# A hybrid decoder trunk on eight cores: where low ranks are normalised, where decay tiles are built, how the state's bf16 copy is made, and the shape of the rope table's work

### What does this kernel compute?

```python
def hybrid_layer(x, cos, sin, ...):
    h = rmsnorm(x, norm_g)
    (a_h, a_b, a_c, a_z, s_z, s_x, s_b, s_c, s_dt,
     c_qa, c_kv, c_kr, c_z) = split(h @ w_in)          # 256x4, 384, 384, 256, 256, 6, 256, 128, 32, 384 columns
    y_a = a_b * conv3(a_c * a_h) * silu(a_z)            # A: gated short convolution
    # B: Mamba-2 SSD, 6 heads of 64, 2 groups, state 128, chunks of 128
    #    xbc = silu(conv4(cat(s_x, s_b, s_c)) + b); then, chunk by chunk:
    #    scores = (C B^T) * exp(segsum(dt*a)); y = scores @ xd + exp(cs) * (C @ state)
    #    state  = state * exp(sum dt*a) + B^T (decay * xd)
    #    y_b = rmsnorm_per_group((y + x*D) * silu(s_z))
    # C: latent attention
    q = rmsnorm(c_qa, q_norm_g) @ w_qb                  # rank 256 -> 6 heads x (64 + 32)
    kv = rmsnorm(c_kv, kv_norm_g) @ w_kvb               # rank 128 -> 6 heads x (64 + 64)
    q_rope, k_rope = apply_rope(q_rope, cos, sin), apply_rope(c_kr, cos, sin)
    y_c = causal_attention(q_nope, q_rope, k_nope, k_rope, v) * silu(c_z)
    return x + cat(y_a, y_b, y_c) @ w_out

ang = positions * inv_freq        # cos and sin of it make the rope table
for l in range(2): x = hybrid_layer(x, ...)
return rmsnorm(x, final_norm_g)
```

### What was edited?

Five things change. ScalarE no longer copies the ranks out of PSUM: it squares them from PSUM, and VectorE normalises them from PSUM; a block's rope key is projected ahead of its kv rank, and TensorE waits for VectorE's norms instead of ScalarE's copies before it uses a bank again. The first score and decay tiles move from between the low ranks and attention's gate tiles to places among these, with another order of banks, and the first ten value tiles come two gate tiles later. In the scan VectorE writes `Sb` by an addition of `Sf` and PSUM instead of a cast of the new `Sf`, ahead of the addition that writes `Sf`, so both wait for the old state's readers; GpSimd's decay waits for the second addition. The rope table's arguments are made on 128 partitions of 1024 elements, loaded by two transfers, and two sines put the halves in place.

```diff
--- before.py
+++ after.py
@@ -167,10 +167,10 @@
         CTb = xT[:, 12288:14336].bitcast(BF16)
         BTb = xT[:, 14336:16384].bitcast(BF16)
         MC = layout(("rope", F32, S_LEN), ("qan", BF16, 2 * S_LEN), ("kvn", BF16, S_LEN), ("KT", BF16, S_LEN),
-                    ("qar", F32, 1024), ("kvr", F32, 512), ("c", F32, 512), ("d", F32, 512),
+                    ("-", F32, 1536), ("c", F32, 512), ("d", F32, 512),
                     ("sq0", BF16, 512), ("sq1", BF16, 512), ("sq2", BF16, 512), ("e", F32, 512), ("g", F32, 512))
         AST = yT[:, 4 * S_LEN:8 * S_LEN].bitcast(F32)
-        RP = {"d": yT[:, 2 * S_LEN:4 * S_LEN].bitcast(F32), "i": yT[:, 4 * S_LEN:6 * S_LEN].bitcast(F32)}
+        RP = {"d": yT[:, 2 * S_LEN:3 * S_LEN].bitcast(F32), "t": yT[:, 3 * S_LEN:4 * S_LEN].bitcast(F32)}
         MC2 = layout(("o", F32, 256), ("ytok", BF16, 16 * 128), off=3 * S_LEN)
         MC2["V"] = layout(("V", BF16, 6 * 396), off=MY["@xd0"])["V"]
         NACC = layout(("acc", F32, 512), off=10664)["acc"]
@@ -321,7 +321,7 @@
 
         def czb(i):
 
-            return (3, 7, 5, 1, 0, 2)[i % 6] if i < 12 else (7, 3, 5, 2)[i - 12]
+            return (5, 2, 3, 7, 6, 1, 0, 5, 2, 3, 1, 0, 7, 5, 2, 3)[i]
 
         czb_of = [czb(i) for i in range(16)]
         czb_free = [max([j for j in range(i) if czb_of[j] == czb_of[i]], default=None) for i in range(16)]
@@ -563,7 +563,7 @@
                                         rhs=XDD(c)[:, g * 192:(g + 1) * 192], start=True, stop=True)
                     ins.then_inc(*ssd_mm.did(l, c, "S"))
                     if c >= 1:
-                        on.wait_ge(*y_dve.at(l, c - 1, "Sb"))
+                        on.wait_ge(*y_dve.at(l, c - 1, "y1" if c >= 2 else "Sb"))
                         if c == 1:
                             on.wait_ge(*cz_act.at(l, 14))
                         for g in range(2):
@@ -586,6 +586,7 @@
 
                 for c in range(16):
                     if c == 0:
+                        on.wait_ge(*cz_act.at(l, 11))
                         decays(l, 2)
                     chunk(c)
                     if 1 <= c < 14:
@@ -613,7 +614,7 @@
                         on.wait_ge(*bk_ok.at(l, 15))
                         on.wait_ge(*dt_dve.at(l, "r"))
                     if tb >= 2:
-                        on.wait_ge(*c_act.at(l, tb - 2, "q1"))
+                        on.wait_ge(*c_dve.at(l, tb - 2, "q1"))
                     proj(q[0], s, 0, 128, tb).then_inc(*c_mm.did(l, tb, 0))
                     proj(q[1], s, 128, 128, tb).then_inc(*c_mm.did(l, tb, 1))
                     if tb == 0:
@@ -624,35 +625,34 @@
                         pe.matmul(ps[7][0:96, 192:320], lhsT=SM["la"], rhs=tri_f, start=True, stop=True).then_inc(*cs_mm.did(l))
                         on.wait_ge(*z_act.at(l, 15))
                     else:
-                        on.wait_ge(*c_act.at(l, tb - 1, "kv"))
-                    proj(3, s, 256, 128, tb).then_inc(*c_mm.did(l, tb, 2))
-                    if tb >= 1:
                         on.wait_ge(*c_dve.at(l, tb - 1, "e"))
                     proj(5, s, 384, 64, tb).then_inc(*c_mm.did(l, tb, 3))
                     if tb >= 1:
-                        on.wait_ge(*cn_act.at(l, tb - 1, "kvln"))
+                        on.wait_ge(*c_dve.at(l, tb - 1, "kv"))
+                    proj(3, s, 256, 128, tb).then_inc(*c_mm.did(l, tb, 2))
                     for kc in range(2):
                         on.wait_ge(*c_act.at(l, tb, "sq%d" % kc))
                         ins = pe.matmul(ps[2][:, :], lhsT=ones_b, rhs=MC["sq%d" % kc], start=kc == 0, stop=kc == 1)
                     ins.then_inc(*cn_mm.did(l, tb, "q"))
                     on.wait_ge(*c_act.at(l, tb, "sq2"))
                     pe.matmul(ps[4][:, :], lhsT=ones_b, rhs=MC["sq2"], start=True, stop=True).then_inc(*cn_mm.did(l, tb, "kv"))
-                on.wait_ge(*rows_ok.at(l))
-                on.wait_ge(*c_act.at(l, 2, "q1"))
-                decays(l, 0)
-                on.wait_ge(*cn_act.at(l, 3, "kvln"))
-                group_scores(l, 0)
                 on.wait_ge(*load_ring[CW].at(l, "C1"))
                 on.wait_ge(*load_small.at(l))
                 for i in range(16):
                     if i == 0:
-                        on.wait_ge(*c_act.at(l, 3, "kv"))
+                        on.wait_ge(*c_dve.at(l, 3, "e"))
                     if i == 1:
-                        on.wait_ge(*c_act.at(l, 3, "q1"))
+                        on.wait_ge(*cn_act.at(l, 3, "qln"))
                     if i == 2:
-                        on.wait_ge(*c_dve.at(l, 3, "e"))
+                        on.wait_ge(*cn_act.at(l, 3, "kvln"))
+                        group_scores(l, 0)
+                        on.wait_ge(*c_dve.at(l, 3, "kv"))
                     if i == 3:
+                        on.wait_ge(*rows_ok.at(l))
+                        decays(l, 0)
+                    if i == 4:
                         decays(l, 1)
+                    if i == 5:
                         on.wait_ge(*dl_ok.at(l, 1))
                     if czb_free[i] is not None:
                         on.wait_ge(*cz_act.at(l, czb_free[i]))
@@ -660,14 +660,14 @@
                         ins = pe.matmul(ps[czb_of[i]][:, 0:384], lhsT=XN(i // 4, kc, (i % 4) * 128, 128),
                                         rhs=W(CW, kc, 0, 384), start=kc == 0, stop=kc == 7)
                     ins.then_inc(*cz_mm.did(l, i))
-                    if 2 <= i < 12:
-                        kt = i - 2
+                    if 4 <= i < 14:
+                        kt = i - 4
                         on.wait_ge(*(v_dve.at(l, kt - 1) if kt else mt_ok.at(l, 0)))
                         on.wait_ge(*c_dve.at(l, 3, "kv"))
                         pe.matmul(ps[4][:, 0:384], lhsT=kvn[:, kt * 128:(kt + 1) * 128], rhs=wkv[:, :], start=True,
                                   stop=True).then_inc(*v_mm.did(l, kt))
                     if i == 9:
-                        on.wait_ge(*c_dve.at(l, 3, "kv"))
+                        on.wait_ge(*cz_act.at(l, 4))
                     if i >= 10:
                         prep(l, preps[i - 10])
 
@@ -940,20 +940,14 @@
                 dt_stage(l)
                 for tb in range(NTB):
                     q = (0, 1) if tb % 2 == 0 else (6, 7)
+                    for kc in range(2):
+                        on.wait_ge(*c_mm.at(l, tb, kc))
+                        act.activation(out=MC["sq%d" % kc], in_=ps[q[kc]][:, :],
+                                       func=AF.Square).then_inc(*c_act.did(l, tb, "sq%d" % kc))
+                    on.wait_ge(*c_mm.at(l, tb, 2))
+                    act.activation(out=MC["sq2"], in_=ps[3][:, :], func=AF.Square).then_inc(*c_act.did(l, tb, "sq2"))
                     if tb >= 1:
                         on.wait_ge(*c_dve.at(l, tb - 1, "kv"))
-                        on.wait_ge(*cn_mm.at(l, tb - 1, "kv"))
-                    for kc in range(2):
-                        on.wait_ge(*c_mm.at(l, tb, kc))
-                        act.activation(out=MC["qar"][:, kc * 512:(kc + 1) * 512], in_=ps[q[kc]][:, :],
-                                       func=AF.Copy).then_inc(*c_act.did(l, tb, "q%d" % kc))
-                        on.wait_ge(*c_act.at(l, tb, "q%d" % kc))
-                        act.activation(out=MC["sq%d" % kc], in_=MC["qar"][:, kc * 512:(kc + 1) * 512],
-                                       func=AF.Square).then_inc(*c_act.did(l, tb, "sq%d" % kc))
-                    on.wait_ge(*c_mm.at(l, tb, 2))
-                    act.activation(out=MC["kvr"], in_=ps[3][:, :], func=AF.Copy).then_inc(*c_act.did(l, tb, "kv"))
-                    on.wait_ge(*c_act.at(l, tb, "kv"))
-                    act.activation(out=MC["sq2"], in_=MC["kvr"], func=AF.Square).then_inc(*c_act.did(l, tb, "sq2"))
                     on.wait_ge(*cn_mm.at(l, tb, "q"))
                     act.activation(out=MC["c"], in_=ps[2][:, :], func=AF.Ln, scale=1.0 / 256.0,
                                    bias=1e-6).then_inc(*cn_act.did(l, tb, "qln"))
@@ -1017,7 +1011,9 @@
                 branch_a(l, range(0 if l else 2, 6))
                 if l == 0:
                     on.wait_ge(*rope_dve.at())
-                    act.activation(out=rope[0:64, :], in_=RP["d"][0:64, :], func=AF.Sin).then_inc(*rope_act.did())
+                    for i in range(2):
+                        act.activation(out=rope[0:64, i * 1024:(i + 1) * 1024], in_=RP["d"][i * 64:(i + 1) * 64, :],
+                                       func=AF.Sin).then_inc(*(rope_act.did() if i else rope_act.did(0)))
                 branch_a(l, range(6, 8))
                 conv(l)
                 lora(l)
@@ -1150,19 +1146,20 @@
                 for c in range(16):
                     y = Y[c % 2]
                     on.wait_ge(*ssd_mm.at(l, c, "S"))
+                    if c == 0:
+                        dve.tensor_copy(out=Sb, in_=ps[7][:, 0:384]).then_inc(*y_dve.did(l, c, "Sb"))
                     if c >= 1:
```

(38 more changed lines are left out.)

### What does the profiler show before the change?

One profiled execution on the slowest core, in us unless ns is written; L12 is line 12 of the kernel. 1 busy time (PEld: TensorE's weight loads), 2 busy tenths in 40 slices (PEclk: granted clock), 3 DMA queues, 4 the chain that ended last, 5 costly groups with the idle time before them and its releaser, 6 DMA issues.

```text
span 914.1 us, 17727 instructions; the slowest of 8 cores (907.1 to 914.1 us)
## 1 busy us (share of the span) xinstructions
PE 805.8 (88%) x5847; PEld 444.1 (49%) x5938; DVE 587.2 (64%) x896; ACT 589.8 (65%) x1038; POOL 247.9 (27%) x266
## 2 busy tenths in 40 slices
PE   3889999988886799999999999998888688998994
PEld 1344455534554466664445445543455455666442
DVE  2499677665589356544868477767478835554497
ACT  3681387765478999993431148776548898898333
POOL 0010000058498200005610000007858710000560
PEclk9899999999968899999999999999986789999998
DMA  8983203200000395007970220220000069200045
GB/s 223 304 162 37 35 1 41 35 24 1 1 1 2 77 226 162 3 2 149 227 161 1 36 34 1 42 36 22 1 1 1 2 136 243 84 3 2 1 162 207
DMA packets 46306, 66.08 MB, mean 72 GB/s; under 512 B 5414, under 2 KB 23386, under 8 KB 46138
## 3 DMA queue, kind: packets, MB, share of 16 engines
q1 hardware_dynamic: 27210, 47.71, 17.5%
q0 software_dynamic: 18144, 16.89, 13.7%
q10 hardware_dynamic: 864, 0.35, 0.2%
HBM read 64.74 MB, written 17.45 MB: 90 GB/s over the span
## 4 chain that ended last, share of the span: by engine, by line
PE 64%; DVE 10%; issue 9%; ACT 9%; SPq 4%; POOL 2%; DMA 1%; DVEq 0%; ACTq 0%; POOLq 0%
PE psa L400 21%; PE psa L771 10%; PE psa L706 9%; PE psa L660 5%; PE psa L726 5%; PE psa L520 4%; SPq L1500 3%; PE psa L689 2%; ACT xn_sb L896 2%; DMA xT_sb<-xT 1%; DVE xn_sb L1251 1%; DVE xT_sb L1048 1%; PE psa L551 1%; PE psa L503 1%; PE psa L694 1%
## 5 line engine op out<-in xcount | busy, mean ns | idle before, releaser
L400 PE MATMUL psa<-xn_sb,ring 128*128 128x512 bf16 (+1 forms) x1085 | 245.3, 381 | 3.3 <-ACT scr_sb L848 1.8
L400 PEld LDWEIGHTS psa<-xn_sb,ring 128*128 128x128 bf16 (+1 forms) x1112 | 108.6, 99 | 129.5 <-issue 8.9
L896 ACT ACTIVATE xn_sb<-psa 128x1024 bf16<-128x1024 f32 (+2 forms) x160 | 138.3, 894 | 8.9 <-PE psa L726 4.6
L1342 POOL DMA_DIRECT2D ring<-w_in x12 | 10.7, 895 | 401.8 <-PE psa L400 252.7
L802 ACT ACTIVATE xn_sb<-xT_sb 128x512 bf16<-128x512 f32 x96 | 58.3, 626 | 78.8 <-DVE xT_sb L1306 72.0
L1094 DVE SCALAR_TENSOR_TENSOR scr_sb<-scr_sb,vec_sb 128x1024 f32<-128x1024 f32 x72 | 92.3, 1284 | 25.8 <-ACT scr_sb L848 20.8
L896 ACT ACTIVATE ring<-psa 128x1024 bf16<-128x1024 f32 (+1 forms) x80 | 71.5, 894 | 5.1 <-PE psa L726 2.6
L706 PE MATMUL psa<-xn_sb,scr_sb 128*128 128x512 bf16 (+3 forms) x226 | 64.4, 362 | 5.9 <-ACT xn_sb L896 2.2
L1051 DVE SCALAR_TENSOR_TENSOR xn_sb<-xT_sb,vec_sb,scr_sb 128x512 bf16<-128x512 f32 x64 | 48.2, 813 | 29.6 <-ACT scr_sb L811 29.5
L706 PE MATMUL psa<-xn_sb,ring 128*128 128x512 bf16 (+3 forms) x222 | 60.2, 343 | 6.7 <-DVE xn_sb L1251 3.1
L1306 DVE TENSOR_TENSOR xT_sb<-xT_sb,psa 128x512 f32<-128x512 f32 x64 | 42.9, 682 | 31.0 <-PE psa L771 31.0
(11 more groups left out here) (193 smaller groups left out, 1566.9 us busy)
## 6 DMA issues: line engine op xcount, KB each, us to landing
xT_sb<-xT SPq DMA_DIRECT2D x64, 256.0 KB, 12.8
x1T<-xT_sb SPq DMA_DIRECT2D x32, 256.0 KB, 8.0
xT_sb<-x1T SPq DMA_DIRECT2D x32, 256.0 KB, 15.6
outT<-xT_sb SPq DMA_DIRECT2D x32, 256.0 KB, 2.4
ring<-w_in POOLq DMA_DIRECT2D x6, 768.0 KB, 9.6
yT_sb<-w_in SPq DMA_DIRECT2D x8, 512.0 KB, 16.1
ring<-w_in POOLq DMA_DIRECT2D x4, 1024.0 KB, 18.7
ring<-w_out POOLq DMA_DIRECT2D x2, 1024.0 KB, 21.8
```

Source lines behind the costliest of these rows:

```text
L400: ins = pe.matmul(ps[psi][0:m, :], lhsT=W(s, kc, c0, m), rhs=XN(tb, kc), start=kc == 0, stop=kc == 7)
L896: act.activation(out=PT(p)[:, 0:w], in_=psa[:, scores_in(p):scores_in(p) + w], func=AF.Exp, scale=scale).then_inc(*p_act.did(l, p))
```

### How fast was the old version?

| | |
|---|---|
| median of 3 runs | 913.87 us (912.09 to 915.77) |
| the profiled execution's own time | 916.39 us |
| span of its slowest core (core 4) | 914.1 us |
| spans of the other cores | 907.1 to 912.8 us |
| busy, slowest core | PE 805.8 (88%), DVE 587.2 (64%), ACT 589.8 (65%), POOL 247.9 (27%) |
| chain that ended last | PE 64%, DVE 10%, issue 9%, ACT 9%, SPq 4%, POOL 2% |
| ACT eviction of a 128x512 f32 bank, L820 | mean 598 ns |
| mean granted clock, core 4 and the others | 0.946, and 0.958 to 0.961 |

### Faster or slower?

Change in run time: -1.4%.

| | before | changed |
|---|---|---|
| median | 914.82 us (4 runs) | 901.3 us (899.5 to 903.29, 4 runs) |
| ratio, 95% interval | | 0.9862 (0.9826 to 0.9899) |
| span of the slowest core | 914.1 us | 900.0 us |
| busy: PE, DVE, ACT, POOL (core 4 both times) | 805.8, 587.2, 589.8, 247.9 us | 803.1, 572.8, 575.4, 241.5 us |

The ratio leaves out one run of the kernel before, at 952.79 us, in which a die ran at a lower clock; without it the median before is 913.87 us.

A forecast was written before the change was run, and what follows sets the result against it. TensorE was taken to pace the low-rank stage, while no engine idles long in the scan. Low ranks and placement 9.8 us plus scan 3.6 us gave 13.4 us off 913.9, so 900.5 us, range 890 to 909.

The forecast's parts named there:

- The low-rank term: Low-rank stage: without ScalarE's copies TensorE saves 1.9 us in each of three blocks, less 0.5 us each; 8.4 us in all.
- The placement: Between low ranks and gate tiles: decay tiles now standing behind gate tiles save TensorE's wait, 0.7 us a layer.
- a clock kept up as a possible extra: Low-rank stage: more gain would come if the denser stage kept the granted clock up; no size given.
- The scan, 3.6 us forecast: Scan: an addition of 547 ns replaces the 659 ns cast and GpSimd gets the state earlier; 0.12 us for each of 30 chunks.
- The rope table, nothing forecast: Rope table: half the time on VectorE, but TensorE is busy 20.8 of 21.0 us there, so no gain.
- The strongest way to be slower: Scan: state's addition, now second, delays TensorE's state term and GpSimd's decay 0.5 us; 15 us lost, 919 us; slower 0.03.

### Why was the prediction right, and which steps missed?

**The main cause.** TensorE stopped standing still in the low-rank stage and at its end. In it a sum of squares had to wait for ScalarE to copy a rank out of PSUM and then to square the copy, and behind it the first decay, score and gate tiles waited for ScalarE. From the first sum of squares to the scan's first state term the two layers took 59.2 and 56.9 us before and 53.1 us each after, 9.8 us of the 11.9 us by which the median core ends earlier. With the copies alone put back into the changed kernel these stretches took 55.6 us each on cores at full clock, and the kernel 0.994 of the time before, against 0.985 to 0.986 for the whole change. With 4.8 us of such copies a layer given back to ScalarE, but with nothing waiting for them, the low-rank stage kept its length (26.7 and 26.4 us, against 26.4): it was the chain, not ScalarE's load.

**The low-rank term, 8.4 us forecast, was too large.** The forecast took 1.9 us of idle time in each of three blocks, left 0.5 us for the last square, and counted this for both layers. The wait was the right one. The three blocks took 28.6 and 27.5 us before and 25.0 us in both layers after, 6.0 us less; and the kv sum of the first block, which had not waited before, now waits 0.4 us, so that from the first sum of squares to the last only 4.9 us were won. The waits for squares in layer 0, 4.6 us in three blocks, had given 1.5 us a block. The 1.9 us came from a stretch of 21 us that held the stops of three blocks and the start of the wait for the scores, divided by 2.2 blocks. In layer 1 these waits were 3.9 us, and the forecast had taken them to be layer 0's.

**The placement, 0.7 us a layer forecast: this step failed.** It was priced as the one wait of 0.7 us in front of the first score tile. The fourth gate tile also waited 1.1 us for the decay exponential in both layers before, and after the change neither wait is left: 3.6 us in the two layers. The forecast also added the placement to the PSUM reads as if each gained by itself. Once VectorE reads PSUM, a bank is free only when VectorE has normalised, no longer when ScalarE has copied; the diff says so. With the old placement put back alone, the changed kernel took 0.997 of the time before, some 10 us more than with it, and 8.1 us of that stood in the low ranks and gate tiles: the first gate tile then waits 1.4 us for the last kv norm, beside the old waits of 0.7 and 1.1 us. In layer 1, on cores at full clock, the same stretch took

| | ranks copied by ScalarE | ranks read from PSUM |
|---|---|---|
| old placement | 56.86 us | 56.33 us |
| new placement | 55.62 us | 53.14 us |

PSUM reads alone gain 0.5 us (1.9 us up to the last sum of squares, of which the gate tile's new wait takes 1.4 back), the placement alone 1.2 us, and both together 3.7 us. The first cell is the kernel before, without the scan's and the rope table's change as well; each of these put back alone made the stretch 53.5 and 53.4 us.

**The clock.** The forecast named a clock kept up as a possible extra and gave it no size. In layer 0 it was there. Core 4 before, and after, behind the low ranks (stretch, length, busy us of PE, PEld, DVE, ACT and POOL, granted clock, DMA share, GB/s):

```profile
217.00:221.00 4.00, 3.68 (x14) 1.79 (x15) 2.83 (x4) 1.50 (x3) 1.98 (x3) 0.57 0.02 4
```

```profile
216.00:220.00 4.00, 3.83 (x26) 2.25 (x25) 1.03 (x2) 0.67 (x2) 2.82 (x4) 1.00 0.01 4
```

Before, the stretch at 0.57 held 14 matmuls, after, 26 at the full clock. All eight cores had 0.57 to 0.76 there before and 1.00 after. Before, the gate tiles took 28.2 us in layer 0 and 27.0 us in layer 1, where seven of eight cores kept the full clock, so this was worth about 1.2 us, inside the 9.8 us. The Trainium skill, TensorE: Matmul & The Clock Gate, "What's actually happening", puts it as "the default state is throttled, and activity releases the throttle"; the falls stood behind TensorE's stops here, and with all but stops of 0.4 us gone there was none, which agrees. But the stops alone do not decide it. Layer 1 of the kernel before had stops of the same kind and the clock fell there on one core of eight; with the copies put back it fell on three of eight in each layer and with the old placement put back on six and on two, although all cores made the same stops. What decides on a core is not shown. Each such fall cost 1.7 us in these two runs (57.3 against 55.6 us, 58.0 against 56.3 us).

**That the 9.8 us forecast for this stretch were met is luck.** They were forecast as 8.4 us for the copies and 1.4 us for the placement. They came as 4.9 us, about 3.6 us, and 1.2 us of clock.

**The scan, 3.6 us forecast.** It gave 2.6 and 1.9 us, 4.5 us. The duration was right (550 ns, forecast 547, against 659 for the cast), but not all of it is that: 30 chunks times 0.11 us is 3.3 us. GpSimd also waits less for the state, 2.1 instead of 4.8 us in one layer. With the cast alone put back, the scans took 50.8 and 50.3 us again, against 50.8 and 50.5 us before, and the kernel 0.989 of the time before. How the 4.5 us part between the cast's length and GpSimd's earlier start was not measured.

**The rope table, nothing forecast.** Its seven operations on VectorE took 6.7 instead of 11.5 us, and layer 0 reached its first conv eviction at 104.7 and 105.6 us in two profiles instead of 104.8 us. TensorE was busy 20.8 of 21 us beside these operations before. Nothing gained is shown; with the old table put back alone the kernel took 0.9875 of the time before, against 0.9852, with overlapping intervals.

**The strongest way to be slower.** It was that the state's addition, now second, would delay the next state term and GpSimd. It did move: VectorE's second addition starts 0.46 us behind the first. But GpSimd's wait for the state shrank, since the cast that it used to wait for came later still (it started 0.93 us behind the addition and took 0.78 to 1.1 us in 16 of 30 chunks on core 4).

**What was given back.** In layer 1, TensorE's first six to nine matmuls of 512 columns behind the 128 narrow dt products (128x6) ran at half clock on all eight cores of the changed kernel, and on one core of before. Core 6 of before and of after:

```profile
499.00:511.00 12.00, 12.00 (x138) 6.64 (x135) 5.40 (x10) 1.42 (x3) 0.52 (x1) 1.00 0.51 68
```

```profile
490.00:502.00 12.00, 11.76 (x163) 6.90 (x162) 4.27 (x8) 1.09 (x2) 0.87 (x1) 0.86 0.48 68
```

The clock is 0.86 instead of 1.00. From the last narrow product to the first conv eviction the median core takes 35.1 us with the dip, and the seven cores of before without it take 33.4 us, so it costs 1.7 us, and that is most of the 2.2 us lost between layer 0's attention and layer 1's convolution. The forecast's 13.4 us and the 11.9 us of the cores' ends lie close in part because the clock gain of about 1.2 us in layer 0 and this loss of 1.7 us in layer 1, neither of them priced, nearly cancel.

### What carries over to other kernels?

Letting a later engine read PSUM directly takes a copy off the chain, but it moves the release of the bank from the copying engine to the last reader: find work that needs neither these banks nor that reader, and put it there in the same step, or the wait comes back elsewhere (here 3.2 of 3.7 us in layer 1). Price such parts together, for they do not add. Take the waits of each layer from its own rows, and sum them by name before you divide a stretch by a count. An engine with idle time between its pieces could be given 4.8 us of work a layer in this stage for 0.3 us or less, so count the chain it is in, not its busy share.

### What did the runs show of the hardware?

A cast of 128x384 from SBUF to SBUF on VectorE took 348 ns at best, 776 ns in the median and 1116 ns at worst, while an addition with one input in PSUM took 539 to 555 ns throughout. The rows of both, length min/median/max:

```profile
L1165 DVE CAST ring<-ring x30: 348/776/1116, 247.1 to 722.6; 128x384 bf16<-128x384 f32 x30
```

```profile
L1155 DVE TENSOR_TENSOR ring<-ring,psa x28: 539/553/555, 243.6 to 709.5; 128x384 bf16<-128x384 f32 x28
```

The Trainium skill, SBUF — State Buffer, "Who interferes with whom", says that a cast on VectorE can take the pair of ports that it shares with GpSimd and that an operation with at most one SBUF input outside such modes does not contend. The two rows agree. Over all eight cores of the kernel before, the 34 casts that ran with no GpSimd instruction beside them took 345 to 363 ns, and the 206 others 348 to 1118 ns, 778 in the median: alone the cast is the faster of the two, beside GpSimd mostly the slower.

The half-clock matmuls behind the dt products came and went by core. In layer 0 they stood on 7 of 8 cores before and 7 of 8 after, on 4 of 8 with the placement put back; in layer 1 on 1 of 8 before, on 8 of 8 in both profiles of the changed kernel, and on 5 to 8 in the variants. TensorE shows at most 0.2 us of gap there, only the narrow products. In layer 1 it cost 1.3 to 1.7 us. Why layer 1 of the kernel before escaped it on seven cores stays open; no run was made for it.
